# A decoder step on one core: half of a block change's copy on ScalarE, the first queries spread over two turns, five expert rows summed on VectorE

**Profile.** One profiled execution on the slowest core, in us unless ns is written; L12 is line 12 of the kernel. 1 busy time (PEld: TensorE's weight loads), 2 busy tenths in 40 slices (PEclk: granted clock), 3 DMA queues, 4 the chain that ended last, 5 costly groups with the idle time before them and its releaser, 6 DMA issues.

```text
span 3477.9 us, 52953 instructions
## 1 busy us (share of the span) xinstructions
PE 3207.9 (92%) x17651; PEld 1696.1 (49%) x17651; DVE 2405.5 (69%) x5831; ACT 854.5 (25%) x2031; POOL 2114.8 (61%) x2229
## 2 busy tenths in 40 slices
PE   4999998699999999999999999999999999989977
PEld 2665665454544454545454544454545444534422
DVE  5564324767866776677667766786677667877894
ACT  1322111122222222222222222222222222222221
POOL 0002810366667666766676767666766676776665
PEclk9999999899999999999999999999999999999999
DMA  4335222699999999999999999999999999999998
GB/s 157 107 111 153 77 108 103 220 364 387 409 400 402 396 409 394 399 396 409 399 400 395 408 396 398 398 409 401 401 397 408 394 399 386 408 407 364 409 378 316
DMA packets 381788, 1188.71 MB, mean 342 GB/s; under 512 B 49298, under 2 KB 96790, under 8 KB 381392
## 3 DMA queue, kind: packets, MB, share of 16 engines
q0 software_dynamic: 302112, 1099.09, 81.1%
q1 hardware_dynamic: 77680, 84.07, 7.3%
q10 hardware_dynamic: 1728, 2.16, 0.2%
HBM read 1161.67 MB, written 31.94 MB: 343 GB/s over the span
## 4 chain that ended last, share of the span: by engine, by line
PE 52%; DVE 16%; DMA 10%; issue 10%; POOL 3%; DVEq 1%; ACT 0%; POOLq 0%
PE ep_ps L1437 31%; PE front_ps L1305 9%; DMA rings<-in_peer_v_dram,idx 7%; DVE rings L1820 5%; PE ep_ps L322 5%; PE front_ps L1356 3%; POOL rings L734 3%; DMA rings<-in_peer_u_dram,idx 2%; PE front_ps L1374 2%; DVE top_places L1729 1%; DVE top_places L1732 1%; DVE others L1730 1%; DVE top_val L1731 1%; DVE top_idx L1733 1%; DVE top_val L1728 1%
## 5 line engine op out<-in xcount | busy, mean ns | idle before, releaser
L1437 PE MATMUL ep_ps<-rings,diag 128*128 128x512 f32 x4096 | 2003.7, 616 | 126.7 <-DMA rings<-in_peer_v_dram,idx 109.8
L734 POOL DMA_INDIRECT rings<-in_peer_u_dram,idx x1024 | 978.1, 955 | 650.3 <-issue 382.6
L1820 DVE CUSTOM_DVE_ANT_0 rings<-rings,x_ps 128x1024 f32<-128x1024 f32 x1024 | 1238.5, 1212 | 71.7 <-DMA rings<-in_peer_u_dram,idx 68.4
L734 POOL DMA_INDIRECT rings<-in_peer_v_dram,idx x1024 | 989.3, 966 | 369.1 <-issue 274.9
L1437 PEld LDWEIGHTS ep_ps<-rings,diag 128*128 128x128 f32 x4096 | 719.7, 192 | 905.9 <-issue 596.7
L1556 ACT ACTIVATE diag<-ident,act_v 128x128 f32<-128x128 f32 x1024 | 379.0, 393 | 561.7 <-PE ep_ps L1437 561.7
L1374 PEld LDWEIGHTS front_ps<-h1T,wq_ring 128*128 128x128 f32 x1728 | 216.3, 198 | 47.5 <-issue 47.5
L1374 PE MATMUL front_ps<-h1T,wq_ring 128*128 128x128 f32 (+1 forms) x1728 | 216.5, 278 | 1.2 <-issue 1.2
L492 PE MATMUL job_ps<-rings,w_ring 128*128 128x352 f32 (+2 forms) x672 | 208.7, 473 | 7.9 <-DMA w_ring<-in_w_in_dram 4.0
L1536 ACT ACTIVATE q_T<-front_ps 128x128 f32<-128x128 f32 (+1 forms) x144 | 38.3, 266 | 666.6 <-PE front_ps L1374 666.6
L322 PE MATMUL ep_ps<-rings 128*128 128x352 f32 x576 | 197.3, 477 | 0.0
(11 more groups left out here) (350 smaller groups left out, 3043.1 us busy)
## 6 DMA issues: line engine op xcount, KB each, us to landing
wq_ring<-scratch_wq_tiles SPq DMA_DIRECT2D x44, 512.0 KB, 7.2
rings<-in_peer_u_dram,idx POOLq DMA_INDIRECT x1024
rings<-in_peer_v_dram,idx POOLq DMA_INDIRECT x1024
ops<-scratch_op_blocks SPq DMA_DIRECT2D x35, 256.0 KB, 9.2
scratch_wq_tiles<-in_w_q_dram SPq DMA_DIRECT2D x16, 512.0 KB, 5.3
w_ring<-in_w_in_dram SPq DMA_DIRECT2D x12, 512.0 KB, 4.1
rings<-in_w_in_dram SPq DMA_DIRECT2D x12, 512.0 KB, 6.8
xrow<-in_x_prompt_dram SPq DMA_DIRECT2D x8, 512.0 KB, 3.7
```

Of the source, the lines that this page charges most:

```text
L734: return pool.indirect_dma_start(out=ring, out_offset=None, in_=table, in_offset=bass.IndirectOffsetOnAxis(ap=index, axis=0))
L1437: mm = pe.matmul(out_ps[:, half, :], diag[:, s % DIAGS, :], v[:, row % RING, half * 512:(half + 1) * 512], start=head == 0 and s == 0, sto ...
L1820: dve.tensor_tensor_reduce(u[:, row % RING, :], u[:, row % RING, :], x, 1.0, 0.0, ALU.mult, ALU.add, hu[:, par, s:s + 1]).then_inc(dots, 1)
```

**Starting point.**

| | us |
|---|---|
| median of the 3 runs | 3478.28 |
| the profiled execution | 3479.65 |
| its span | 3477.9 |
| input and projection, up to the first dot | 610.7 |
| turns 0 and 1 | 61.1 and 53.0 |
| turns 2 to 7 | 256.8 |
| a block's eight turns from then on | 347 to 349 |
| from the last row's dot to the end of the span | 60 |

**Task.**

```python
q = (xt @ w_q).reshape(T, 8, 2, 128)              # queries: 8 heads x 2 halves
sc = einsum('thpd,hpnd->thpn', q, sub_keys)       # 128 key scores per half
s_top, i_top = top_k(sc, 16)                      # per half
best, pos = top_k(sums of the 16 x 16 pairs, 16)  # per head: 16 experts
gate = softmax(best)
hu = einsum('tkd,td->tk', peer_u[idx], x)         # 128 rows of 1024 per token
act = gelu(hu) * gate
out = einsum('tk,tkd->td', act, peer_v[idx])      # 128 rows of 1024 per token
h2 = layer_norm(ALPHA * h1 + out)
```

**Patch.**

1. `REST_TURNS` = 2: the last 31 steps of block 0's front are spread over turns 0 and 1, about one in a slot, where they all were in turn 0. Block 1's front begins in turn 2, at four steps in three slots (`FIRST_FRONT`), and ends in slot 12 of turn 7.
2. Block changes: ACT copies `out_ps` in two halves at the head of turn n = 1, ahead of its diagonals; DVE's copy goes. PE does the slot's recurrence step first, then each half of the first row as soon as its half has been copied. The residual moves from slot 0 to slot 8 (`REST_AT`), and with it `rest_added`, SP's load of `h` and the store of y behind it.
3. The gates of a turn's last eight rows move from the end of the turn on DVE to behind the dot of slot 1 of the next turn, in every turn.
4. At the end, rows 9, 12 and 14 of the last head and rows 1 and 4 of the samples are multiplied and summed by DVE (`take_v`) in two accumulators of 128x1024 in the free ring of u. The prompt rows' sum is added in DVE's last copy of `out_ps`; the samples' is added by one more pair of products on PE. PE and ACT skip these five rows.

The core of the diff:

```diff
+        LAST_ON_DVE, SAMPLE_ON_DVE = (9, 12, 14), (1, 4)
+        on_dve = [PAIRS_LEFT - TOPK + s for s in LAST_ON_DVE] + [PAIRS_LEFT + e for e in SAMPLE_ON_DVE]
+        last_acc, samp_acc = u[:, 0, :], u[:, 1, :]
+        def sums_before(row):
+            return row - len([r for r in on_dve if r < row])
...
+        REST_TURNS, FIRST_FRONT = 2, (4, 3)
...
-            if isinstance(turn, int) and turn == 1:
-                return [2 * s, 2 * s + 1]
+            if isinstance(nb, int) and nb == 1:
+                slot = (n - REST_TURNS) * TOPK + s
+                return list(range(slot * FIRST_FRONT[0] // FIRST_FRONT[1], (slot + 1) * FIRST_FRONT[0] // FIRST_FRONT[1])) if slot >= 0 else []
...
-            left = FRONT_END - HEAD_SCORED[1]
-            for i in range(s * left // TOPK, (s + 1) * left // TOPK):
+            left, slots = FRONT_END - HEAD_SCORED[1], REST_TURNS * TOPK
+            for i in range(s * left // slots, (s + 1) * left // slots):
...
+                if row in on_dve:
+                    pool.wait_ge(v_taken, on_dve.index(row) + 1)
+                elif row >= 0:
+                    pool.wait_ge(v_used, RING + sums_before(row) + 1)
...
+                    steps = front_steps(turn, n, nb, s)
+                    if old_block is not None and s == 0:
+                        for f in steps:
+                            front_slot(nb, f)
+                        steps = []
...
-                            pe.wait_ge(sum_read, 1 if old_block is None else old_block + 2)
...
                         for half in range(2):
-                            mm = pe.matmul(out_ps[:, half, :], diag[:, s % DIAGS, :], v[:, row % RING, half * 512:(half + 1) * 512],
+                            if old_block is not None and s == 0:
+                                pe.wait_ge(sum_read, 2 * old_block + 1 + half)
+                            mm = pe.matmul(out_ps[:, half, :], diag[:, number % DIAGS, :], v[:, row % RING, half * 512:(half + 1) * 512],
...
-                        if n == 1 and s == 0:
+                        if n == 1 and s == REST_AT:
...
+                        if e == EACH - 1:
+                            pe.wait_ge(v_taken, len(on_dve))
+                            for half in range(2):
+                                pe.matmul(wide_ps[0:NS, half, :], by_token[:, :], samp_acc[:, half * 512:(half + 1) * 512],
+                                          start=False, stop=False)
...
+                if old_block is not None:
+                    act.wait_ge(v_used, (old_block + 1) * (H * TOPK) + RING)
+                    act.wait_ge(y_free, old_block + 1)
+                    for half in range(2):
+                        act.activation(y[:, half * 512:(half + 1) * 512], out_ps[:, half, :], ACT.Copy).then_inc(sum_read, 1)
...
-                if old_block is not None:
-                    finish(old_block, 0)
...
+                    if s == 1 and sums:
+                        gates(turn - 1, 1 - par, 1)
...
-                gates(turn, par, 1)
-                if spread:
                     return
...
+            def take_v(row):
+                i = on_dve.index(row)
+                dve.wait_ge(v_landed[row % RING], (row // RING + 1) * 16)
...
+                if first:
+                    ins = dve.tensor_scalar(acc, v[:, row % RING, :], gate, None, ALU.mult)
+                else:
+                    dve.wait_ge(v_taken, i)
+                    ins = dve.scalar_tensor_tensor(out=acc, in0=v[:, row % RING, :], scalar=gate, in1=acc, op0=ALU.mult, op1=ALU.add)
...
-                    dve.tensor_copy(y[:, :], flat(out_ps[:, :, :])).then_inc(sum_read, 1)
+                    dve.wait_ge(v_taken, len(LAST_ON_DVE))
+                    dve.tensor_tensor(y[:, :], flat(out_ps[:, :, :]), last_acc, ALU.add).then_inc(sum_read, 2)
...
                 for part in range(6):
+                    if part == 3:
+                        take_v(on_dve[-1])
                     finish(b, part)
```

More of the change, by code:

```diff
@@ L1266, in next_v @@
                         pool.wait_ge(stored, 16 * 6)
-                if row >= 0:
-                    pool.wait_ge(v_used, RING + row + 1)
+                if row in on_dve:
+                    pool.wait_ge(v_taken, on_dve.index(row) + 1)
+                    pool.sem_inc(waited_pool, 1)
+                elif row >= 0:
+                    pool.wait_ge(v_used, RING + sums_before(row) + 1)
                     pool.sem_inc(waited_pool, 1)
@@ L1445, in a_turn @@
                         sample_state(nb)
-                    for f in front_steps(turn, n, nb, s):
+                    for f in steps:
                         front_slot(nb, f)
-                    if isinstance(turn, int) and turn == 0:
-                        front_rest(front_slot, s)
+                    if isinstance(turn, int) and turn < REST_TURNS:
+                        front_rest(front_slot, turn * TOPK + s)
                 if not dots_left:
@@ L1563, in a_turn @@
                         act.wait_ge(act_ready, turn * 2 + 1)
-                    if i < TOPK and sums or i >= TOPK and dots_left:
+                    if (i < TOPK and sums or i >= TOPK and dots_left) and (turn - 1) * TOPK + i not in on_dve:
                         diagonal(i)
@@ L1587, in a_turn @@
                     for e in range(EACH):
-                        act.wait_ge(v_used, turn * TOPK + e + 1 + RING - DIAGS)
-                        act.activation(diag[:, e % DIAGS, 0:NS], by_token[:, :], ACT.Copy, scale=samp_hu[:, e:e + 1]).then_inc(diag_ready, 1)
+                        if PAIRS_LEFT + e in on_dve:
+                            continue
+                        number = sums_before(PAIRS_LEFT + e)
+                        act.wait_ge(v_used, number + 1 + RING - DIAGS)
+                        act.activation(diag[:, number % DIAGS, 0:NS], by_token[:, :], ACT.Copy, scale=samp_hu[:, e:e + 1]).then_inc(diag_ready, 1)
             def finish(b):
@@ L1811, in a_turn @@
                     dve.tensor_tensor(samp_hu[:, :], samp_hu[:, :], samp_gate[:, :], ALU.mult).then_inc(act_ready, 1)
+                    dve.wait_ge(dots, turn * TOPK + EACH)
+                    dve.wait_ge(act_ready, turn * 2 + 1)
+                    for row in on_dve[:len(LAST_ON_DVE) + 1]:
+                        take_v(row)
                     return
```

37 lines of the change are left out of this document (23 added, 14 removed).

**Outcome.** The kernel now needs 0.6% less time.

The changed kernel takes **3458.77 us**, the median of 4 runs (3456.37 to 3460.04), where the kernel before, run beside it, takes 3479.40 (4 runs, 3476.59 to 3484.09). The ratio is 0.994, with a 95% interval of 0.9928 to 0.9952: 20.6 us faster. The forecast was 3443 us in a range of 3426 to 3462, so the time lies in the range, but of 35 us only 20.6 came, and it lies outside the 3436 to 3452 that stood for the forecast itself. The profiled execution took 3459.07 us, its span 3457.3.

What follows compares the result with a forecast made beforehand. DMA engines were taken as the bound from turn 5 on, PE close behind, PE at the end. Terms 11 + 18 + 1 + 5 = 35 us off 3479.65 gave 3444.6, as a median 3443 us; range 3426 to 3462.

Steps and rivals of the forecast that it cites:

- A: Start: work is only moved, turns 2 to 7 lose the whole 24 us; 24 us gained in all, 3454; chance 0.14.
- B: Block changes: ACT comes no sooner than DVE did, PE idles and cools as before; 17 us in all, 3461; chance 0.11.
- (a): Turns 2 to 7, recurrence: 58 products fill 43.5 slots at 2.68 us, 0.12 over the DMA floor; 5.2 us lost.
- (b): Turns 2 to 7, group norm, mix and LayerNorm in 12 slots: 6.2 us lost, plus 0.5 for six steps ahead.
- (c): Turns 2 to 7, queries: 42 steps in 31.5 slots, DVE needs 94.7 us against a floor of 85.7; 9.0 lost.
- E: Slots with more than one front step run on engine round trips; turns 2 to 7 take 315 us, total 3488; chance 0.08.
- the other 1.7 us: Block changes: 1.7 us gained in each of six turns besides the clock, the row starting a microsecond sooner.
- I estimate 5.9 us from that: End: gain left from 7.0 us off PE's path once the gather round of the six-tile ring is counted.
- The bound below, 1.9: End: lowest gain, 5.9 - 5 x 0.79 = 1.9 us, if all five DVE products hold a gather on POOL.
- F: Little happens: A and B together, only the end gains, 3472 to 3478; chance 0.05.
- C: The rings smooth it: start and block changes near their upper ends, 45 us or more, 3433; chance 0.12.
- D: POOL is held at the end: 32 us in all, 3446; chance 0.50 together with the forecast.

Runs made afterwards that it cites:

- gates alone: Only the late gates (last eight rows' gates behind the dot of slot 1 of the next turn) on top of the kernel before: 3470.58 us, ratio 0.9976.

**Why the prediction was right, and where it was not.**

*The number.* It came into the range through the range's width of 36 us, 3 us from its upper end, between what rivals A (3454) and B (3461) gave; neither happened. That it fell there is luck.

*The bound.* "From turn 5 on the DMA engines are the bound" holds for turns n = 5 to 7 and 0; the steady rate is 408 to 409 still. For turns n = 1 to 3 it was wrong, and this is the step on which part 2 failed: I called PE "close behind", and it was level with them or ahead. In turn n = 4 (turn 36: 46.3 us at 381 GB/s, PE busy for 42.2 of them) it is neither.

*Part 1, forecast 11 us, measured 9.4 alone.* Turn 0 at 43.9 was 44.7. Turn 1 at 46 was 41.4: the 4 us that I added for engines waiting for one another did not come, and both sums under it, 43 and 42, were too high as well (DVE is busy for 34.84 us, PE for 33.86). In turns 2 to 7 I expected 20.9 us of loss and there are some 22. By windows between the dots of slots 0, 43, 60 and 92 of the six turns it is (a) 3.8 for 5.2, (b) 10.3 for 6.7, (c) 8.3 for 9.0; (b), the mix in 12 slots, is the term that was too small. The total of 276.8 us against 270 is mostly the bytes that turn 8 no longer needed. (c) was put down to DVE, but in turn 6 PE is busy for 49.49 of 50.4 us, DVE for 40.58. Rival A (the whole 24 us only moved) and rival E (305 us or more for those six turns) are out.

*Part 2, forecast 18 us, measured 6.4 alone and 1.1 or less on top of the rest.* The signs at the change were right: the half copies, the row a microsecond sooner, the clock at 1.00 in seven turns. The turns' lengths were not: 46.4 to 47.1 us and 50.5, where I wrote 43 to 44, and PE's 0.69 us was to be below 0.6. The 1.7 us for the clock in four changes were right (1.8 measured). The term that was mis-sized is the other 1.7 us, for the row "a microsecond sooner" and DVE's earlier dots, in six changes, with 1 us in turn 57: it gave from nothing to half a microsecond, 114.8 us from close to last product at turn 41 before and after, 114.3 in "gates alone". "15 to 18 us of loss gone" just came true (30 to 15) and was worth half of it, because PE set the time of those turns.

*Part 3, forecast 1 us, measured 8.8 alone and 2.0 or less on top.* I read the 2.57 us of the earlier trace rows as a wait in front of the copy and gave its removal wholly to part 2. Two edits that cut one chain share its price; each has to be costed alone, then the second on top of the first. The sum of the two forecasts, 19, against 10.5 measured (20.6 less 8.5 and 1.6) is 8.5 of the 14.4 us by which the forecast was too high; the rest is part 1 (2.5) and part 4 (3.4).

*Part 4, forecast 5 us, measured 1.6 alone and 1.0 in the ledger.* The 7.0 us left PE, but "I estimate 5.9 us from that" for the round of six tiles was a guess without a landing time. At 6.0 to 6.6 us from gather to landing (rows 2, 3 and 5 of the samples) the ring leaves 0.9. The bound below, 1.9, was for POOL's lengthened gathers, five of them at 0.79 us. Three were lengthened, by 0.35, 0.63 and 0.89 us, and with the accumulator in PSUM the end is 1.4 us shorter; the lower bound should have held the ring too.

*Rivals.* F (only the end gains) and E (315 us for turns 2 to 7) are out, A too: 9.4 us of part 1 stayed. B is out by the timeline, C by the time. D is real and small. What happened was none of them: parts 2 and 3 remove one and the same cost.

**What to carry to other kernels.**

Before two edits are added up, ask whether both cut the same chain, and price the second with the first in place. Idle time of a resource (here the DMA engines' missing rate) is a gain only where that resource is the bound: look for a window in which another engine is busy for its whole length. Taking rows from an engine in front of a ring helps no more than the ring's round allows, so price the landing time first.

**What was not expected of the hardware.**

The clock of TensorE decides more than the stop itself. In the first six changes PE idles for 2.1 us each; it was granted 0.96 over the turn in four of them and 1.00 in two, with the same instructions. (At the seventh, turn 57, it idles for 1.3 us and is granted 1.00.) And it moved: with only the start changed and stops of 2.2 us, five of the six are at 0.96, turn 9 among them, which was not before. With stops of 0.69 or 0.86 us no turn n = 1 fell in any kernel. What picks the changes that fall stays open.
